# Swapping the two free dimensions of a VectorE multiply from PSUM into SBUF

### What does this kernel compute?

```python
x = x + gate_m * y
h = adaln(x, norm_ffn_g[layer], shift_f, scale_f)
x = x + gate_f * peer_ffn(h, ...)

def one_chunk(x_c):                       # in peer_ffn
    ...
    experts = jnp.take_along_axis(cand_idx, pos, axis=-1)
    g = jax.nn.softmax(top_s, axis=-1)
    act = jax.nn.gelu(jnp.einsum('td,thkd->thk', x_c, expert_u[experts]), approximate=False)
    return jnp.einsum('thk,thkd->td', (g * act).astype(x_c.dtype), expert_v[experts])
```

### What was edited?

The multiply visits the same elements of W and of PSUM, in another order: tokens outside and j inside, where it had j outside and tokens inside. PSUM is then read in the order in which it lies (4-byte steps), and W is read and written in steps of 1,024 bytes; before, PSUM was read in steps of 512 bytes and W in runs of four elements.

```diff
                 def times(it, b):
                     dve.wait_ge(*after("gate_mult", l, it * 4 + (b + 5)))
-                    w = W[:, :, bass.ds(it * 16 + 4 * b, 4)]
-                    V.tensor_tensor(w, w, ps[:, b, :].rearrange("p (t j) -> p j t", t=4),
+                    w = W[:, :, bass.ds(it * 16 + 4 * b, 4)].rearrange("p j t -> p t j")
+                    V.tensor_tensor(w, w, ps[:, b, :].rearrange("p (t j) -> p t j", t=4),
                                     ALU.mult).then_inc(s("gated"), 1)
```

### What does the profiler show before the change?

The page is one execution under the profiler, slowest core; times in us unless marked ns, Lnnn a source line. Parts: engine busy times, 40 slices in busy tenths (PEclk is TensorE's granted clock), DMA queues, the critical chain, the costliest instruction groups (busy, mean ns, idle before and its releaser), DMA issues. The chain is left out here.

```text
span 2406.9 us, 42170 instructions
## 1 busy us (share of the span) xinstructions
PE 2053.2 (85%) x12468; PEld 1801.0 (75%) x12468; DVE 1747.0 (73%) x2680; ACT 1151.0 (48%) x1878; POOL 967.5 (40%) x536
## 2 busy tenths in 40 slices
PE   2848789999996699999997669888888866999998
PEld 2734789999996577877865449888888865888886
DVE  6882379999997755777759334999999877555555
ACT  2351345544547744544543323444444486455553
POOL 1600158777778900000046011677667698000000
PEclk8878899999999999999999789999999988999999
DMA  9439147666650046788751361566556500566555
GB/s 362 161 106 223 59 114 174 158 156 175 158 143 31 0 157 225 284 310 314 281 199 47 79 148 44 151 161 158 149 148 154 151 0 0 187 194 194 192 192 166
DMA packets 220771, 379.37 MB, mean 158 GB/s; under 512 B 22839, under 2 KB 155703, under 8 KB 215353
## 3 DMA queue, kind: packets, MB, share of 16 engines
q1 hardware_dynamic: 220734, 378.89, 52.8%
HBM read 375.64 MB, written 3.15 MB: 157 GB/s over the span
## 5 line engine op out<-in xcount | busy, mean ns | idle before, releaser
L1316 POOL TENSOR_TENSOR lo<-uT,hi 128x1024 fp32r<-128x1024 f32 x256 | 616.9, 2425 | 335.3 <-ACT hi L1218 313.7
L1035 DVE TENSOR_TENSOR lo<-ring,hi 128x1024 fp32r<-128x1024 f32 x256 | 313.4, 1224 | 239.0 <-PE ps L678 235.8
L1218 ACT ACTIVATE hi<-uT 128x1024 fp32r<-128x1024 f32 x256 | 269.6, 1057 | 232.4 <-DVE uT L919 228.2
L646 PE MATMUL ps<-hT_hi,hi 128*128 128x256 f32 x2048 | 299.7, 290 | 65.3 <-ACT hi L1218 64.9
L919 DVE STREAM_TRANSPOSE uT<-ring 128x1024 f32<-128x1024 f32 x256 | 311.4, 1235 | 26.6 <-DVE routes L323 6.8
L646 PEld LDWEIGHTS ps<-hT_hi,hi 128*128 128x128 f32 x2048 | 269.9, 196 | 75.6 <-ACT hi L1218 75.0
L646 PE MATMUL ps<-hT_hi,lo 128*128 128x256 f32 x2048 | 295.0, 287 | 13.3 <-POOL lo L1316 13.2
L1290 ACT ACTIVATE hi<-ring 128x1024 fp32r<-128x1024 f32 x256 | 268.8, 1050 | 63.7 <-DMA ring<-in_peer_v 63.4
L646 PE MATMUL ps<-hT_lo,hi 128*128 128x256 f32 x2048 | 292.5, 286 | 0.0
L678 PE MATMUL ps<-hi,w_hi 128*128 128x512 f32 x1024 | 276.6, 392 | 12.9 <-DVE lo L1035 12.9
L646 PEld LDWEIGHTS ps<-hT_hi,lo 128*128 128x128 f32 x2048 | 264.3, 192 | 23.1 <-POOL lo L1316 22.4
(11 more groups left out here) (208 smaller groups left out, 2594.3 us busy)
## 6 DMA issues: line engine op xcount, KB each, us to landing
ring<-in_peer_u SPq DMA_DIRECT2D x1024, 128.0 KB, 3.0
ring<-in_peer_v SPq DMA_DIRECT2D x256, 512.0 KB, 3.6
ada<-in_ada_w SPq DMA_DIRECT2D x12, 2048.0 KB, 9.5
ada<-in_ada_w SPq DMA_DIRECT2D x24, 1024.0 KB, 7.4
wq<-in_peer_wq SPq DMA_DIRECT2D x8, 2048.0 KB, 28.1
w_in<-in_w_in_cd SPq DMA_DIRECT2D x6, 2048.0 KB, 11.8
w_in<-in_w_in_ab SPq DMA_DIRECT2D x4, 2048.0 KB, 19.0
w_out<-in_w_out_ab SPq DMA_DIRECT2D x1, 4096.0 KB, 13.1
```

The costliest lines, as they stand in the source:

```text
L646: last = mm(dst, w[:, P * k:P * k + P], m[:, k, :], start=n == 0, stop=n == 3 * KC - 1)
L1035: V.tensor_tensor(lo[b % 2][:, :], ring[b][:, :], hi[b][:, :], ALU.subtract).then_inc(s("v_lo"), 1)
L1218: A(hi[b % 4][:, :].rearrange("p (c g i) -> p c g i", c=KC, g=4), uT[b % 4][:, :].rearrange("p (g c i) -> p c g i", g=4, c=KC), ACT.Copy). ...
L1316: nc.gpsimd.tensor_tensor(lo[b % 2][:, :].rearrange("p (c g i) -> p c g i", c=KC, g=4), uT[b % 4][:, :].rearrange("p (g c i) -> p c g i", ...
```

### How fast was the old version?

| | |
|---|---|
| median of 3 runs | 2413.98 us (2409.02 to 2418.17) |
| profiled execution, own time | 2409.02 us |
| profiled execution, span | 2406.9 us |
| busy in the span: TensorE, VectorE | 2053.2 us (85%), 1747.0 us (73%) |
| busy in the span: ScalarE, GpSimd | 1151.0 us (48%), 967.5 us (40%) |
| mean granted TensorE clock | 0.947 of full speed |
| the gate multiply, first to last start | 736.5 to 2040.3 us of the span (two layers) |

### What was predicted before the run?

The prediction took the gate stage to be bound by VectorE and TensorE handing buffers round a ring, neither saturated. About half of 69 us added VectorE time lands: 2414 + 36 = 2450 us, range 2408 to 2478.

### What happened to the run time?

Run time went up by 1.3%.

The kernel after the change takes 2446.07 us (median of 4 runs, 2440.79 to 2449.90) against 2414.32 us before (median of 4 runs, 2409.02 to 2418.17). The ratio is 1.0131 with a 95% interval of 1.0108 to 1.0152: slower by 1.3%, or 32 us. The profiled execution of after has a span of 2441.4 us, 34.5 us more than that of before.

A forecast was written before the change was run, and what follows sets the result against it.

The forecast's parts named there:

- PSUM's order gives nothing: Gate multiply's PSUM operand: reading it in unbroken runs saves nothing, as 681 ns with hops matches 686 ns in order.
- The hop in SBUF costs: Gate multiply's W operand: each 1,024-byte hop costs one more 1.05 ns step, 537 ns per multiply, 69 us over 128.
- a ring: Gate stage: VectorE (99 of 130 us busy) and TensorE (91 us) hand buffers round, neither saturated.
- About half lands: Gate stages: of 69 us added VectorE time 36 us lands; VectorE's 49 us wait for gate products may swallow some.
- The strongest rival: Gate multiply: the hop is free in SBUF as in PSUM, multiply stays 681 ns, time 2414 us; chance of same 0.40.

### Why the time came out near the forecast

The kernel got 32 us slower (ratio 1.0131, interval 1.0108 to 1.0152) because VectorE's gate multiply went from 681 to 1299 ns. Neighbouring elements of W now lie 1,024 bytes apart in its read and in its write. This made VectorE, which had been waiting, the engine that fills the gate stage: in the second layer it was busy for 91.4 of 115.9 us and is busy for 127.3 of 131.4.

- **PSUM's order gives nothing: right.** The prediction read that from the old multiply, which hopped 512 bytes through PSUM at 681 ns while a multiply-sized subtract took 686 ns in order. With PSUM read in order and W left as it was, the multiply took 681 ns and the kernel 2416.5 us.
- **The hop in SBUF costs: right, and a little under-sized.** The prediction took one more element step of 1.05 ns per hop, 537 ns per multiply and 69 us in all; it measured 618 ns and 79 us. That size was a guess from the price of an element, as no row had such a hop, and it came near by luck: the cost is not one step per hop but a price in the read and another in the write. Reading alone with the hop cost 354 ns, writing alone 362 ns. The Trainium skill, "SBUF — State Buffer", section "Specifications (TRN2)", says that SBUF is read in 16-byte lines, that two hits in a line are needed for full rate, and that each crossing to a new line pays. These runs agree in the main: with four neighbours in each line the multiply took 681 ns, with two 712 ns, with one 1102 ns where the lines lay next to each other and 1299 ns where they lay a kilobyte apart.
- **What bounds the stage: wrong.** The prediction said that VectorE and TensorE handed buffers round a ring with neither saturated. GpSimd was the one that set the pace, and its busy time stood in the same row of the trace as theirs: 112.8 of 130 us, against 99.2 and 91.2 us. Ahead of its one-hot rows it waited for TensorE for only 1.6 us in both layers together. When GpSimd was given four one-hot rows per turn of the loop (16 tokens) instead of six, the old kernel's second gate stage fell from 115.9 to 94.4 us and its time to 2369.1 us. VectorE, busy for 90.1 of those 94.4 us, was next in line.
- **"About half lands": near by number, not by reason.** No share of the added work lands; what lies under the GpSimd pace is free, and what lies above it lands whole. VectorE alone needs 94.3 us for a stage (94.3 and 94.4 with less GpSimd work) and the stages took 117.6 and 115.9 us. So 22.4 us per stage were to spare on average, 22.4 / 64 = 0.35 us per multiply. With the hop in the read alone or in the write alone the multiply lasted 0.35 and 0.36 us longer, and the kernel took 2413.6 and 2412.0 us, no more than before. The full change added 0.62 us; with less GpSimd work on both sides, where VectorE fills the stage, the order of W alone moved the two stages from 94.3 and 94.4 to 131.0 us each, 73 us in all. Of these, 2 x 22.4 = 45 us were covered by GpSimd, which leaves 28 us. The two stages grew by 29.3 us. VectorE's wait for the gate products shows the same from its side: it fell from 49.2 to 6.6 us. That the time still came within 4 us of 2450 us is in part luck: the added work was put 10 us too low (69 against 79 us), and what would be swallowed of it some 17 us too low (33 us against 79 - 29 = 50 us), and the two misses offset each other.
- **The way it might have ended on the other side.** The strongest rival was that the hop would be free in SBUF as it is in PSUM. It is not: 1299 against 681 ns. A run of four elements, sixteen bytes, hides it, and that is what the old order had.

With the hop in the write alone the stages took 113.4 and 113.5 us, 2 to 4 us less than before. VectorE sets the pace there too, as it is idle for only 4.3 us of the first stage: from a multiply's start to the next instruction's it took 0.89 us, against 0.60 us before and 0.96 us with the hop in the read alone, whose stages took 117.4 and 117.3 us. The pace of GpSimd is not one number either. The mean length of its one-hot rows was 1049 ns before and 988 ns with the hop in the write alone, and lay between 924 and 1195 ns in all these kernels; it was highest where an extra VectorE compare stood ahead of each multiply.

What stays open: why one stage with W in runs of two took 112.8 us and the other 117.3 us. GpSimd waited for TensorE for less than 1 us in each, so its pace differed between them (busy for 100.8 and 104.1 us), and one run does not show why.

### What carries over to other kernels?

Let the innermost dimension of a VectorE operand in SBUF run over at least two, better four, neighbouring fp32 elements, and put the hop into the PSUM operand if one of the two has to hop: 681 ns against 1299 ns for the same 512 elements here. Before charging added engine time to the total, find the engine whose own queue hardly waits for the others in that stage (here GpSimd, 1.6 us in both layers), and compute what the changed engine needs by itself (here 94.3 of 116 to 118 us). In this kernel the difference was free, and what went beyond it landed.

### What did the runs show of the hardware?

- A hop of 1,024 bytes in SBUF at every fp32 element costs VectorE in both directions: a multiply of 512 elements lasts 354 ns longer when it reads so, 362 ns when it writes so, and 618 ns when it does both. Counted from its start to that of the next instruction, it is 0.36, 0.29 and 0.61 us. The size of the hop matters as well: with both directions, 421 ns at 16 bytes against 618 ns at 1,024. Two neighbours at a time, and then the hop, cost 31 ns.
- The 512-byte hop through PSUM cost VectorE nothing: 681 ns with it and 681 ns in order.
- GpSimd's one-hot row of 128 elements took 782 ns at best, 1049 ns on average with one VectorE compare per multiply in the stage, and 1195 ns with two. The Trainium skill, "GPSIMD Engine Reference", section "Key points", says that GpSimd shares its SBUF interfaces with VectorE and contends with VectorE instructions that have two SBUF inputs. The trace agrees: the extra compare has two SBUF inputs, and it alone was added. Single rows point the same way: before the change, the 53 of 192 rows with less than 0.1 us of a compare beside them took 786 ns on average, and the 86 with 0.5 us or more took 1321 ns, though a longer row also meets more compares.
